# Seven matrix products of the output projection moved ahead of attention's last value products

## The chip, the cores and the metric

The kernel runs on one core of one Trainium2 chip. The metric is the device time of one launch in microseconds (us): the median of three runs before the change is 1370.96 us, the lowest 1369.11, the highest 1371.2. The engines are called PE (TensorE, matrix products), DVE (VectorE), ACT (ScalarE), POOL (GpSimd) and SP (SyncE, which here only issues transfers).

## The reference, cut to what matters

The reference is one block of a hybrid model on 1024 tokens of width 1024: a gated delta rule with 8 heads (`ya`) and a sparse attention with 8 heads (`yb`), merged by two gates. The change concerns the end of attention and the merge:

```
ob = jnp.einsum('bthc,chd->bthd', o_lat, w_uv[l]).reshape(B, T, DSA_W) * jax.nn.silu(zb)
yb = ob @ w_o_dsa[l]
...
ga, gb = jnp.split(jax.nn.sigmoid(gl), 2, axis=-1)
out = (ga * ya + gb * yb) @ w_out[l]
x = x + gate[:, None] * out
return rms_norm(x, final_g)
```

`ga * ya` has been computed and stored earlier in the kernel (`merge_half` in memory). What is left at the end of attention is `ob @ w_o_dsa`, the product with `gb`, the sum, and `@ w_out` with the final normalisation.

## The kernel before, in words

Everything is computed transposed, and every fp32 product is made of three half-precision ones: an operand is held as a high and a low part, and `three` (lines 94, 95, 96) issues hi x hi, hi x lo and lo x hi into one accumulator. "A product" below means such a triple. All 8 PSUM banks of 512 columns are allocated by hand (`g.ps`), and every wait on a semaphore is written out; nothing is scheduled by a planner. Each engine runs its own program in the order in which the code has it.

**Attention** (`phase_attention`) runs over 64 steps, 8 heads times 8 blocks of 128 queries, two steps to a pair, 32 pairs. For step n PE computes `logits(n)`; DVE adds the mask and takes the peak (line 2611), ACT takes the exponential and the high part (2565, 2571), DVE the low part (2622); SP transposes both by a DMA (2433); and three pairs later PE computes `values(n)`, 128x128 products, i + 1 of them for query block i. DVE multiplies the pair's result by the gate (`gate`, 2632) and POOL splits it into high and low (2675, 2677), in place of the queries in `g.q_hi` and `g.q_lo`. The last of POOL's 32 signals, `b_l`, says that `ob` is complete.

**The drain.** After the last logits there are three rounds of the loop left in which PE has only value products (steps 58 and 59, then 60 and 61, then 62 and 63). In front of each, `begin_projection(part)` issues 4, 5 and 5 products of the output projection `ob @ w_o_dsa`: contraction blocks 0 to 6 (heads 0 to 6, which are complete by then) of row block b = 0, both halves of the tokens. Block 7 needs the last head.

**The merge** (`phase_merge`). PE runs `project_blocks`: first seven products (contraction blocks 0 to 6) of row block b = 1, first token half, with no wait; then a wait for all 32 of `b_l`; then sixteen accumulators in turn, t x s x b x half = 2 x 2 x 2 x 2, each ended by its contraction block 7 and a signal `proj`. Three of them have been begun; the others have all 8 products. `w_ready` counts the loads and splits of the 256-wide pieces of `w_o_dsa` (POOL, lines 2235 and 2237), `free` the banks given back. For each accumulator DVE multiplies it by the gate `gb` (2298), adds the stored half (2301), ACT takes the high part (2270) and DVE the low part (2304, signal `lo_ok`). Then PE multiplies by `w_out`, 8 token blocks i, in two column parts of 8 products each. The first token block waits before contraction block k for `lo_ok` to reach 2k + 1, thus before k = 7 for 15 of the 16.

What SP, POOL, ACT and DVE do in the merge begins with `attention_left`, which waits for all of `b_l` and for the last value product (`pv`):

```
def attention_left(engine):
    engine.wait_ge(g.b_l, NT * H // 2)
    engine.wait_ge(g.pv, NT * H // 2)
```

Only behind this wait does SP issue the loads of the merge: two pieces of weights (1 MB each), two blocks of `x`, `final_g`, the gate row (512 KB each), and then, for accumulator n, `gb` (256 KB, line 2204) and the stored half (256 KB, line 2208). The buffers they fill are those that attention has used.

Of the kernel before, what the change touches and what calls it, by code (L numbers as in the profile page):

```python
# [91 lines left out]
def three(pe, out, a_hi, a_lo, b_hi, b_lo, first, last):  # L92

    pe.matmul(out, a_hi, b_hi, start=first, stop=False)  # L94
    pe.matmul(out, a_hi, b_lo, start=False, stop=False)  # L95
    return pe.matmul(out, a_lo, b_hi, start=False, stop=last)  # L96
# [2029 lines left out]
def project_rows(nc, g, s, b, half, k):  # L2126

    n = 4 * s + 2 * b + half
    cols = slice(half * BANK, (half + 1) * BANK)
    at = PROJECT_BANK[n] * BANK  # L2130
    return three(nc.tensor, g.ps[:, at:at + BANK], g.w_hi[:, s, k, b * P:(b + 1) * P], g.w_lo[:, s, k, b * P:(b + 1) * P],
                 g.q_hi[:, k, cols], g.q_lo[:, k, cols], k == 0, k == KD - 1)


def project_blocks(nc, pe, g, w_ready, proj, free):


    for k in range(KD - 1):
        project_rows(nc, g, 0, 1, 0, k)
    pe.wait_ge(g.b_l, NT * H // 2)  # L2140
    for t in range(2):
        for s in range(2):
            pe.wait_ge(w_ready, t * 2 + s + 1)
            for b in range(2):
                for half in range(HALVES):
                    begun = t == s == 0 and (b, half) != (1, 1)
                    pe.wait_ge(free, t * 8 + 4 * s + 2 * b + half + 1)
                    for k in range(KD - 1 if begun else 0, KD):
                        last = project_rows(nc, g, s, b, half, k)
                    last.then_inc(proj, 1)  # L2150


def phase_merge(nc, g, block):

    with ExitStack() as ctx:
# [86 lines left out]
        @block.tensor  # L2242
        def _(pe):
            project_blocks(nc, pe, g, w_ready, proj, free)
            pe.wait_ge(split_ok, 6)
            for i in range(NT):
                if i == 0:
                    pe.wait_ge(free, 20)
                elif i == 1:
                    pe.wait_ge(lo_ok, 16)  # L2250
                else:
                    pe.wait_ge(gate_ok, 2 * i - 2)
                tok = slice(i * P, (i + 1) * P)
                for c0, c1 in PARTS if i == NT - 1 else PARTS[:1] + ((BANK, D),):
                    to = 4 * BANK if c0 == PARTS[2][0] else i % 2 * T + c0
                    for k in range(KD):
                        if i == 0 and c0 == 0:
                            pe.wait_ge(lo_ok, 2 * k + 1)
                        last = three(nc.tensor, g.ps[:, to:to + c1 - c0], m_hi[:, k, tok], m_lo[:, k, tok],
                                     v_hi[:, k, c0:c1], v_lo[:, k, c0:c1], k == 0, k == KD - 1)  # L2260
                    last.then_inc(out_mm, 1)
# [93 lines left out]
def phase_attention(nc, g, block):  # L2355
# [5 lines left out]
    with ExitStack() as ctx:  # L2361
# [27 lines left out]
        N = len(steps)  # L2389
        PAIRS = N // 2  # L2390
        wide = [(i + 1) * P for _, i in steps]
        bank = lambda k: g.ps[:, k * BANK:(k + 1) * BANK]
        two = lambda t, i: t.rearrange("p (i t) -> p i t", t=P)[:, i:NT - i:NT - 1 - 2 * i]
# [48 lines left out]
        def _(pe):  # L2442
# [73 lines left out]
            def begin_projection(part):  # L2516
                pe.wait_ge(b_l, NT // 2 * (2, 5, 7)[part])
                if part == 0:
                    pe.wait_ge(kv_l, 4 * H)
                    pe.wait_ge(g.w_ready, 1)  # L2520
                for k, half in [(k, half) for k in range(KD - 1) for half in range(HALVES)][(0, 4, 9)[part]:(4, 9, 14)[part]]:
                    project_rows(nc, g, 0, 0, half, k)

            for m in range(4):
                piece(m)
            for q in range(PAIRS + 3):
                for n in (2 * q, 2 * q + 1):
                    if n < N:
                        logits(n)
                if q >= PAIRS:  # L2530
                    begin_projection(q - PAIRS)
                for n in (2 * (q - 3), 2 * (q - 3) + 1):
                    if n >= 0:
                        values(n)
                if piece_of(q) is not None:
                    piece(piece_of(q))
                if piece_of(q - 1) is not None:
                    cut(piece_of(q - 1))
# [228 lines left out]
```

## Time and profile before

| | |
|---|---|
| median of three runs | 1370.96 us (1369.11 to 1371.2) |
| time of the profiled execution | 1369.57 us |
| its span, first to last instruction | 1367.8 us |
| PE busy | 1334.2 us (98%) |
| DVE busy | 912.9 us (67%) |
| ACT busy | 718.5 us (53%) |
| POOL busy | 593.7 us (43%) |
| mean granted clock of PE | 0.997 of full speed |

The profile is of one execution, whose time lies 1.4 us under the median. Its times run from the first instruction of the span. PE's matrix products overlap in the array, so that "busy" counts their whole length while the next one starts earlier; the step from one start to the next tells what a product costs in a row of them.

### The profile page before, as it was taken

What the parts mean: (1) busy time and instruction counts of PE and PEld (TensorE: products, weight loads), DVE (VectorE), ACT (ScalarE), POOL (GpSimd) and SP (SyncE); (2) the same over time, 40 slices, a digit from 0 to 9 for tenths busy, and PEclk for the clock granted to TensorE, in tenths of its full rate; (3) what the DMA queues carried; (4) which work ended last, traced back from release to release, by engine and by line L of the source; (5) the groups of instructions that cost most, each with busy time, mean ns of one, the idle gap of its engine ahead of it and who ended that gap; (6) DMA issues with size and microseconds to landing.
All of it is one profiled execution on the core that took longest, in us unless ns stands there. A gap on an engine that the chain in (4) does not pass through costs nothing.

```text
span 1367.8 us, 26191 instructions
## 1 busy us (share of the span) xinstructions
PE 1334.2 (98%) x9966; PEld 803.1 (59%) x9974; DVE 912.9 (67%) x1857; ACT 718.5 (53%) x1490; POOL 593.7 (43%) x653
## 2 busy tenths in 40 slices
PE   6899999999999999999999999999999999999997
PEld 6456994444444456666666666655445777644444
DVE  4889787777432577688788786545733788737544
ACT  4768777786443645556656645333123888701111
POOL 0074677878772434424434423002121688765000
PEclk9999999999999999999999999999999999999999
DMA  9401333333324222323233233335875988985222
GB/s 367 154 9 32 110 95 115 124 109 124 115 71 140 75 79 63 89 64 77 70 98 79 75 98 101 110 104 162 301 253 170 150 162 163 163 275 173 82 92 93
DMA packets 230056, 170.55 MB, mean 125 GB/s; under 512 B 109122, under 2 KB 202154, under 8 KB 228268
## 3 DMA queue, kind: packets, MB, share of 16 engines
q1 hardware_dynamic: 229084, 164.39, 42.7%
q10 hardware_dynamic: 720, 4.46, 0.8%
q8 instruction: 79, 1.29, 0.4%
q14 instruction: 45, 0.37, 0.1%
q0 software_dynamic: 128, 0.03, 0.0%
HBM read 114.40 MB, written 31.15 MB: 106 GB/s over the span
## 4 chain that ended last, share of the span: by engine, by line
PE 54%; POOL 4%; DVE 3%; DMA 3%; issue 2%; ACT 1%; SPq 1%; DVEq 0%; POOLq 0%; ACTq 0%
PE ps L94 15%; PE ps L96 14%; PE ps L95 14%; POOL g_shared L1434 2%; POOL g_shared L1432 1%; DVE g_yq L1674 1%; DMA g_shared<-diagonal_blocks 1%; PE ps L2065 1%; PE ps L1954 1%; DMA g_o<-g_piece 1%; PE ps L2049 1%; PE ps L2044 1%; PE ps L2048 1%; SPq L1321 1%; PE ps L2064 1%
## 5 line engine op out<-in xcount | busy, mean ns | idle before, releaser
L94 PE MATMUL ps<-g_h_hi,g_piece_hi 128*128 128x512 f16 x544 | 207.1, 381 | 1.6 <-PEq L2717 1.6
L95 PE MATMUL ps<-g_h_lo,g_piece_hi 128*128 128x512 f16 x544 | 206.5, 380 | 0.0
L96 PE MATMUL ps<-g_h_hi,g_piece_lo 128*128 128x512 f16 x544 | 206.5, 380 | 0.0
L1432 POOL TENSOR_TENSOR g_shared<-g_shared 128x120 f32<-128x120 f32 (+14 forms) x120 | 56.2, 468 | 174.5 <-DMA g_shared<-diagonal_blocks 164.2
L1042 DVE TENSOR_SCALAR_CACHE_REDUCE a_ada<-a_ada,a_s_all 128x896 bf16<-128x896 f32 (+1 forms) x124 | 113.0, 967 | 1.0
L1674 DVE SCALAR_TENSOR_TENSOR g_yq<-e_raw,g_taps,g_yq 128x1024 f32<-128x1024 f32 x60 | 96.4, 1606 | 22.1 <-ACT g_yq L1496 20.1
L94 PE MATMUL ps<-g_o,g_h_hi 128*128 128x128 f16 (+2 forms) x424 | 100.2, 267 | 3.4 <-DMA g_o<-g_piece 2.7
L96 PE MATMUL ps<-g_o,g_h_lo 128*128 128x128 f16 (+2 forms) x424 | 100.1, 267 | 0.4
L95 PE MATMUL ps<-g_o,g_h_hi 128*128 128x128 f16 (+2 forms) x416 | 97.1, 265 | 0.0
L96 PEld LDWEIGHTS ps<-g_h_hi,g_piece_lo 128*128 128x128 bf16 x544 | 53.2, 98 | 64.3 <-issue 0.2
L94 PEld LDWEIGHTS ps<-g_h_hi,g_piece_hi 128*128 128x128 f16 x544 | 53.3, 98 | 54.4 <-issue 2.0
L95 PEld LDWEIGHTS ps<-g_h_lo,g_piece_hi 128*128 128x128 f16 x544 | 53.3, 98 | 51.3
L1528 ACT ACTIVATE g_shared<-ps,e_s_neg 128x128 f32<-128x128 f32 x56 | 20.6, 367 | 100.4 <-PE ps L2049 100.1
L1434 POOL TENSOR_TENSOR g_shared<-g_shared 128x120 f32<-128x120 f32 (+14 forms) x120 | 59.9, 499 | 9.4
L310 POOL TENSOR_TENSOR a_work<-a_w,a_work 128x512 bf16<-128x512 f32 x48 | 56.5, 1193 | 15.3 <-ACT a_work L738 15.3
L310 POOL TENSOR_TENSOR a_parts<-a_w,a_parts 128x512 bf16<-128x512 f32 x48 | 55.0, 1159 | 13.3 <-ACT a_parts L738 13.3
L1665 DVE TENSOR_TENSOR g_piece_lo<-g_piece,g_piece_hi 128x1024 bf16<-128x1024 f32 x32 | 40.3, 1260 | 27.0 <-ACT g_piece_hi L1583 24.2
L755 ACT ACTIVATE a_ada<-a_ada,a_s_all 128x1024 bf16<-128x1024 f32 (+1 forms) x62 | 57.3, 927 | 0.7 <-DVEq L1064 0.7
L94 PEld LDWEIGHTS ps<-g_o,g_h_hi 128*128 128x128 f16 x424 | 41.4, 98 | 20.7 <-DMA g_o<-g_piece 3.4
L2270 ACT ACTIVATE g_h_hi<-g_arena 128x512 f32 x16 | 10.1, 630 | 80.1 <-DVE g_arena L2301 80.1
L95 PEld LDWEIGHTS ps<-g_o,g_h_hi 128*128 128x128 f16 x424 | 41.5, 98 | 16.1
L2565 ACT ACTIVATE g_o<-g_o,l_top 128x128 f32<-128x128 f32 (+3 forms) x64 | 49.0, 768 | 2.5 <-DVE l_top L2611 2.5
(450 smaller groups left out, 3983.2 us busy)
## 6 DMA issues: line engine op xcount, KB each, us to landing
a_w<-in_w_in SPq DMA_DIRECT2D x17, 1024.0 KB, 6.1
g_piece<-in_w_in SPq DMA_DIRECT2D x34, 512.0 KB, 4.2
channel_gates<-a_ada SPq DMA_DIRECT2D x48, 256.0 KB, 2.2
g_shared<-diagonal_blocks SPq DMA_DIRECT2D x32, 256.0 KB
a_ada<-in_w_ada ACTq DMA_DIRECT2D x4, 1024.0 KB, 9.8
a_x<-in_x SPq DMA_DIRECT2D x8, 512.0 KB, 9.1
delta_gate<-a_ada SPq DMA_DIRECT2D x16, 256.0 KB, 2.6
g_shared<-sums_by_head SPq DMA_DIRECT2D x8, 512.0 KB, 4.1
```

Source lines behind the costliest of these rows:

```text
L94: pe.matmul(out, a_hi, b_hi, start=first, stop=False)
L95: pe.matmul(out, a_hi, b_lo, start=False, stop=False)
L96: return pe.matmul(out, a_lo, b_hi, start=False, stop=last)
L310: nc.gpsimd.tensor_tensor(op_lo[v % 2][:, x], of, op_hi[v % 2][:, x], ALU.subtract).then_inc(w_ready, 1)
L755: nc.scalar.activation(mask[:, g.first[i]:g.first[i + 1]], score[:, g.first[i]:g.first[i + 1]], ACT.Sign, bias=trial[:, 4 + e:5 + e], accu ...
L1042: mark(("count", e), nc.vector.tensor_scalar(spent_of(i), rows_of(i), trial[:, e:e + 1], offset[:, e:e + 1], ALU.is_ge, ALU.add, accum_out ...
L1432: nc.gpsimd.tensor_tensor(part, table[:, j, :, j + 1:BASE], tc[:, :, j:j + 1].broadcast_to([P, NT, left]), ALU.mult).then_inc(sub, 1)
L1434: last = nc.gpsimd.tensor_tensor(tc[:, :, j + 1:BASE], tc[:, :, j + 1:BASE], part, ALU.subtract)
L1528: nc.scalar.activation(n_sb[:, c], at(6 + c, 1), ACT.Copy, scale=(s_neg if i else s_pos)[:, i, h:h + 1]).then_inc(n_ok[c], 1)
L1665: nc.vector.tensor_tensor(w_lo[:, m % 3], w32[:], w_hi[:, m % 3], ALU.subtract).then_inc(w_ready, 1)
L1674: nc.vector.scalar_tensor_tensor(out=y, in0=raw[:, m % 2, PAD - 3 + j:PAD - 3 + j + T], scalar=g.taps[:, tap:tap + 1], in1=y, op0=ALU.mult ...
L2565: nc.scalar.activation(p(n), p(n), ACT.Exp, scale=-1.0, bias=cell(top, n), accum_out=cell(total, n)).then_inc(exp_ok, 1)
```

## The change

Seven products of row block b = 1, first token half, which stood between the last value products and the wait for `b_l`, are issued in the drain instead: contraction blocks 0 to 2 in front of value steps 60 and 61, and blocks 3 to 6 in front of value steps 62 and 63. A wait for all 64 peaks (`top_ok`) stands ahead of the first, since their bank held logits before. In the place they leave, PE now issues seven products of row block b = 1, second token half, which were part of the sixteen accumulators' loop; that accumulator therefore counts as begun. The number of products and all the other engines' programs are the same.

```
@@ project_blocks @@
     for k in range(KD - 1):
-        project_rows(nc, g, 0, 1, 0, k)
+        project_rows(nc, g, 0, 1, 1, k)
     pe.wait_ge(g.b_l, NT * H // 2)
...
-                    begun = t == s == 0 and (b, half) != (1, 1)
+                    begun = t == s == 0
@@ begin_projection @@
                 for k, half in [(k, half) for k in range(KD - 1) for half in range(HALVES)][(0, 4, 9)[part]:(4, 9, 14)[part]]:
                     project_rows(nc, g, 0, 0, half, k)
+                if part == 1:
+                    pe.wait_ge(top_ok, N)
+                for k in ((), (0, 1, 2), (3, 4, 5, 6))[part]:
+                    project_rows(nc, g, 0, 1, 0, k)
```

How it moves PE's instructions. First the place between the five products of the second round of the drain and the value products of step 60 (`g_yq` holds `ob`, `g_shared` the weights, `g_o` the transposed probabilities, `g_h_hi` and `g_h_lo` the values):

```order
 L96 MATMUL ps<-g_yq,g_shared 128x512
+L94 MATMUL ps<-g_yq,g_shared 128x512 [waits l_top_ok]
+L95 MATMUL ps<-g_yq,g_shared 128x512
+L96 MATMUL ps<-g_yq,g_shared 128x512
+L94 MATMUL ps<-g_yq,g_shared 128x512
+L95 MATMUL ps<-g_yq,g_shared 128x512
+L96 MATMUL ps<-g_yq,g_shared 128x512
+L94 MATMUL ps<-g_yq,g_shared 128x512
+L95 MATMUL ps<-g_yq,g_shared 128x512
+L96 MATMUL ps<-g_yq,g_shared 128x512
 L94 MATMUL ps<-g_o,g_h_hi 128x128 [waits l_got,l_kv_l,a_stored0]
```

Nine 512-wide instructions have come in front of step 60, and in the same way twelve in front of step 62. Then PE behind its wait for `b_l` in the merge, at the fourth accumulator:

```order
 L94 MATMUL ps<-g_yq,g_shared 128x512 [waits i_free]
-L95 MATMUL ps<-g_yq,g_shared 128x512
-L96 MATMUL ps<-g_yq,g_shared 128x512
-L94 MATMUL ps<-g_yq,g_shared 128x512
-L95 MATMUL ps<-g_yq,g_shared 128x512
-L96 MATMUL ps<-g_yq,g_shared 128x512
```

The 21 instructions of that accumulator's first seven products are gone from behind the wait; its last product alone stands there now. The seven products in front of the wait are still seven, of the other half.

## Rows read from the trace of the kernel before

**Rows 1.** The page, busy time, share of the span and instructions of each engine

```profile
PE 1334.2 (98%) x9966; PEld 803.1 (59%) x9974; DVE 912.9 (67%) x1857; ACT 718.5 (53%) x1490; POOL 593.7 (43%) x653
```

**Rows 2.** Timeline of PE, drain to output: start, length, instruction, count, [idle before]

```profile
1192.22 0.23 PE L94 MATMUL ps<-g_o,g_h_hi 128*128 128x128 f16 x1 [0.64 <-DMA g_o<-g_piece_hi]
...
1201.39 0.22 PE L94 MATMUL ps<-g_o,g_h_hi 128*128 128x128 f16 x1
...
1202.89 0.38 PE L94 MATMUL ps<-g_yq,g_shared 128*128 128x512 f16 x1
...
1207.43 0.38 PE L94 MATMUL ps<-g_yq,g_shared 128*128 128x512 f16 x1
...
1276.71 0.38 PE L94 MATMUL ps<-g_o,g_h_hi 128*128 128x512 f16 x1
```

**Rows 3.** Weight loads of PE at the first token block: its only wait, 1203 to 1368

```profile
PEld ps L94 <- DVE g_h_lo L2304: 0.3, 1, 0.3
...
1281.19 0.10 PEld L94 LDWEIGHTS ps<-g_o,g_h_hi 128*128 128x128 f16 x1 [0.28 <-DVE g_h_lo L2304]
```

**Rows 4.** Timelines of DVE, POOL and SP behind the last value product

```profile
1203.10 0.42 DVE L2632 TENSOR_TENSOR l_b<-ps,g_o 128x256 f32<-128x256 f32 x1 [4.32 <-PE ps L96]
...
1204.06 0.67 POOL L2677 TENSOR_TENSOR g_yq<-l_b,g_yq 128x256 f16<-128x256 f32 x1
...
1204.76 1.02 SPq L2192 DMA_DIRECT2D g_shared<-in_w_out  x2
...
1208.79 0.43 SPq L2204 DMA_DIRECT2D g_arena<-channel_gates  x1
```

**Rows 5.** Timeline of DVE in the merge

```profile
1218.90 0.69 DVE L2298 TENSOR_TENSOR g_arena<-ps,g_arena 128x512 f32<-128x512 f32 x1 [15.38 <-DMA g_arena<-channel_gates]
1219.68 3.24 DVE L2301 TENSOR_TENSOR g_arena<-g_arena 128x512 f32<-128x512 f32 x1
...
1224.47 0.68 DVE L2298 TENSOR_TENSOR g_arena<-ps,g_arena 128x512 f32<-128x512 f32 x1
...
1227.78 3.55 DVE L2304 SCALAR_TENSOR_TENSOR g_h_lo<-g_arena,g_h_hi 128x512 f32 x1 [0.93 <-ACT g_h_hi L2270]
...
1244.80 0.68 DVE L2298 TENSOR_TENSOR g_arena<-ps,g_arena 128x512 f32<-128x512 f32 x1
...
1277.50 0.69 DVE L2304 SCALAR_TENSOR_TENSOR g_h_lo<-g_arena,g_h_hi 128x512 f32 x1 [0.92 <-ACT g_h_hi L2270]
...
1280.44 0.69 DVE L2304 SCALAR_TENSOR_TENSOR g_h_lo<-g_arena,g_h_hi 128x512 f32 x1 [0.93 <-ACT g_h_hi L2270]
```

**Rows 6.** Timeline of POOL in the merge

```profile
1226.38 4.39 POOL L2237 TENSOR_TENSOR g_shared<-g_shared 128x2048 bf16<-128x2048 f32 x1
...
1253.92 4.39 POOL L2237 TENSOR_TENSOR g_o<-g_shared,g_o 128x2048 bf16<-128x2048 f32 x1
```

**Rows 7.** PE's clock by stretch: stretch, length, busy of each engine, granted clock, DMA

```profile
538.00:539.00 1.00, 1.00 (x7) 1.00 (x7) 0.95 (x3) 0.99 (x1) 0.00 (x0) 0.50 0.05 16
...
541.00:542.00 1.00, 1.00 (x6) 0.45 (x4) 0.70 (x7) 0.59 (x3) 0.00 (x0) 0.79 0.00 0
...
1363.00:1364.00 1.00, 0.00 (x0) 0.00 (x0) 0.00 (x0) 0.00 (x0) 0.00 (x0) 1.00 0.46 174
1364.00:1365.00 1.00, 0.00 (x0) 0.00 (x0) 0.00 (x0) 0.00 (x0) 0.00 (x0) 0.51 0.94 350
```

**Rows 8.** Timeline of PE around these stretches

```profile
525.55 1.95 PE L1990 MATMUL ps<-g_yq 128*128 128x128 f32 x16
...
536.66 1.12 PE L2008 MATMUL ps<-g_arena,g_shared 64*64 64x32 f32 x32 [1.93 <-DVE g_shared L1846]
537.71 3.55 PE L1954 MATMUL ps<-g_yq 128*128 128x128 f32 x16
...
1359.54 0.27 PE L96 MATMUL ps<-g_o,g_h_lo 128*128 128x256 f16 x1
```

**Rows 9.** Timeline of SP, the transposes of steps 62 and 63

```profile
1193.66 1.23 SPq L2433 DMA_TRANSPOSE g_o<-g_piece_lo  x1
1194.99 1.38 SPq L2433 DMA_TRANSPOSE g_o<-g_piece_hi  x1
```

## The prediction, made before the changed kernel was run

> **What bounds the kernel now.** I began with the page's busy times: PE is busy for 98% of the span [rows 1]. So reordering PE's work can only pay where PE waits, and can only cost where another engine then comes too late. Next I read PE's timeline through the drain. There is one gap, 0.64 us, before step 59's value products; it lies ahead of every instruction that the change touches. From 1192.22 on PE runs without a hole: step 62 begins at 1201.39, the seven products of row block 1 at 1202.89, the first accumulator's last product at 1207.43, the first product with `w_out` at 1276.71 [rows 2]. Between the last two lie 321 instructions of 512 columns (9 for three last products, 24 for the fourth accumulator, 96 and 192 for the other twelve), so one costs 69.28 / 321 = 0.2158 us in a row of them. Third, the waits: behind 1203 PE's matmuls are charged with none, and its weight loads with a single one of 0.3 us, at 1281.19, on DVE's line 2304 [rows 3]. That row is small but decides the case. It says that at contraction block 7 of the first token block the low part of the last-but-one accumulator came just in time. The reader should see two tight chains there, PE's own work and DVE's, which end in the same tenth of a microsecond.
>
> Last I followed DVE's chain back, since it starts elsewhere. The last value products let DVE gate (1203.10), POOL split (its last instruction ends at 1204.06 + 0.67 = 1204.73), and 0.03 us later SP issues the merge's first load [rows 4]. The gate `gb` is the fifth kind of load behind it, issued at 1208.79; DVE waits 15.38 us for it and starts at 1218.90 [rows 4, 5]. From then on DVE is never fed late: a round takes 2.94 us alone (1277.50 to 1280.44), 6.78 us where POOL works beside it (three rounds from 1224.47 to 1244.80), and the 15th low part ends at 1280.44 + 0.69 = 1281.13 [rows 5]. PE has no part in this chain except at its head.
>
> **The change, part by part.**
>
> *Seven products removed from behind the wait, seven put into the drain.* 21 instructions x 0.2158 = 4.53 us are spent earlier, and 4.53 us less is left behind the wait. PE's total is unchanged. The gain would be PE's idle time in front of steps 60 to 63, and that is nothing: no gap stands there. The transposes of 62 and 63 were issued at 1193.66 and by 1196.37 [rows 9], and PE found both ready at 1201.39 [rows 2].
>
> *The last value products come later.* Steps 60 and 61 move by 9 x 0.2158 = 1.94 us, steps 62 and 63 by all 4.53 us, so the value products end at about 1207.42 instead of 1202.89.
>
> *The wait for `b_l`.* It moves from 1204.73 to 1209.26. PE still has seven products in front of it, until 1207.42 + 4.53 = 1211.95, so 2.7 us of cover are left, as before. Cost nothing; without these seven it would be some 1.8 us.
>
> *The wait for the peaks.* The last logits have been consumed before step 58's products begin, since their probabilities had to be transposed from them. Cost nothing.
>
> *All that stands behind `attention_left`.* It is queued on SP, POOL, ACT and DVE, and moves by 4.53 us as one block. SP's first load goes out at 1209.3, DVE starts at 1223.4. Nothing in between was waiting for anything else, and POOL, with which DVE collides, is delayed by the same amount, so I keep the pattern of long and short rounds. The 15th low part then ends at 1281.13 + 4.53 = 1285.66.
>
> *What PE finds.* PE comes to the 15th low part when it did before, at about 1281.2, and now waits until 1285.7: **4.5 us** (from 0, if DVE's chain catches up, to 5.5, if transfers or POOL slip by one more microsecond). The other places where the shift could show have room. The second weight piece: POOL ends it at 1226.38 + 4.39 = 1230.77 [rows 6], now 1235.30, and PE wants it after 129 instructions, at 1207.43 + 27.84 = 1235.27. That is a wait of about 0.1 us, inside the 4.5, since it only brings PE nearer to DVE. The first bank is given back at 1218.90 + 0.69 = 1219.59 [rows 5], now 1224.1, and is also wanted at 1235.27. The last weights are split at 1258.31 [rows 6], now 1262.8, and wanted at 1276.71. Behind the first token block PE's work is 48 x 0.2158 = 10.4 us for each block, and all that it feeds is late by the same amount. Nothing gives the 4.5 us back.
>
> *The clock.* A PE that stands still for 4.5 us may fall to its lower clock. In this trace the granted clock was 0.50, which is 1.2 of 2.4 GHz, from 538.0 to about 541.4, after a gap of 1.93 us and 1.12 us of small 64x64 products [rows 7, 8]; after the last product (end 1359.81) it was still 1.00 until 1364 and 0.51 behind it, so 4.2 us of standing still were enough [rows 7, 8]. 16 fp32 products took 3.55 us in the low spell and 1.95 us at full clock [rows 8]: a spell costs at most 1.6 us. Part of it may pass while PE is waiting; the least I set at 0.6 us, and I take 1.1, the middle. The Trainium skill ("TensorE: Matmul & The Clock Gate", Part 1) says that the throttled state is the default and that activity releases it, and its section on oscillation speaks against this change: a wait long enough is paid a second time by cold products behind it. By that rule the sum is 5.6 us, without it 4.5. The trace's two falls agree with it, though neither shows what a wait of this length does before dense work.
>
> **Sum.** 4.5 + 1.1 = 5.6 us. The profiled execution, 1369.57 us with a span of 1367.8, would become 1375.2; it lies 1.4 us under the median of the runs. To the median I add the same: 1370.96 + 5.6 = **1376.5 us**, +0.4%. About 0.2%, 2.7 us, is what a measurement of this kernel can tell from no change.
>
> **The rivals.**
>
> *The wait alone, clock kept.* For it: the wait of 4.5 us is hardly longer than the 4.2 us of the tail, at whose end the clock had only just fallen, and PE is at full work on both sides of it. Against: the spell at 538 came after a gap of less than half that length [rows 7, 8]. Time 1370.96 + 4.5 = 1375.5 us. Chance 0.32.
>
> *DVE catches up: no change.* In DVE's chain the rounds beside POOL lose 6.78 - 2.94 = 3.84 us each; lines 2301 and 2304 took 3.24 and 3.55 us where they met a POOL subtraction of 4.39 us [rows 5, 6], against 0.69 us alone. Both chains are restarted by landing transfers, each in its own time. If they land so that one subtraction runs while DVE is waiting, or reading the product from PSUM, DVE wins back 3.84 us and the delay is 0.7 us: 1371.7 us. It decides from a slip of POOL against DVE of about 2 us on. For it: the losses are large and differ from round to round. Against: both start from the same signal, and the same order of loads follows. Chance 0.11. The Trainium skill ("SBUF — State Buffer", "Who interferes with whom") says that a DVE instruction with two SBUF inputs and a POOL instruction that reads SBUF lock each other out for a whole instruction, whoever comes first; line 2298, whose one input is in PSUM, stays at 0.68 to 0.69 us, as the rule has it. It leaves both outcomes open.
>
> *The cover in front of step 62 pays.* If in most executions the transposes land later than in this one, 4.5 us more of work in front of them hides a wait that the profile does not show. It would have to exceed 4.5 + 2.7 us to be told as faster. Nothing in the rows is that late; just past the bound the time would be 1370.96 - 2.9 = 1368.1 us. Chance 0.03.
>
> *More than the sum.* The clock stays low for a second spell, or POOL meets DVE once more: + 3 us, 1379.5 us. Chance 0.07.
>
> **How the numbers follow.** The forecast, wait and clock, has 0.47. Slower by over 0.2%: 0.47 + 0.32 + 0.07 less a few hundredths for a partial catch-up, 0.84; within 0.2%: 0.13; faster: 0.03. The range takes in the wait with and without the clock and the half of a catch-up below them, and ends under the second spell: 1372.8 to 1378.8. The forecast's own range is 1375 to 1378.
>
> **What would show it.** PE: no new gap before 1235, value products ended near 1207.4. SP's first load at 1209.3, DVE's first 2298 at 1223.4, its 15th 2304 ending at 1285.7. One wait of PE on line 2304 of about 4.4 us at 1281, then, or not, some products at a step of about 0.43 us and a granted clock of 0.50. The span ends at about 1373.4. I am wrong if PE has a gap in front of step 62 in the profile before that I have overlooked, if DVE starts its rounds at 1219 in spite of the later signal, if its 15th low part ends before 1283, or if the time is lost elsewhere, at `b_l` or at the second weight piece.

## The result, and the profile after

The changed kernel is slower: 1376.01 us median of six runs (1374.08 to 1378.08), against 1369.76 us for six runs of the kernel before (the three of the table ahead of the prediction are among them). The ratio is 1.0047 with a 95% interval of 1.0036 to 1.0058, so 4.9 to 7.9 us. The profiled execution took 1375.34 us and its span 1373.5 us, 5.7 us more than before. PE is busy for 2.5 us more than before, which is the time that some instructions took longer (the eight more matrix instructions in this row are most likely records that the trace of before lacks, since the weight loads are 9974 in both):

```profile
PE 1336.7 (97%) x9974; PEld 803.8 (59%) x9974; DVE 913.2 (66%) x1857; ACT 719.0 (52%) x1490; POOL 595.8 (43%) x653
```

Single runs of these kernels spread over several microseconds (the 26 runs of before in the first group of experiments over 7), and much of that arises ahead of the drain: in the profiles below the first value product of step 59 starts anywhere from 1190.66 to 1196.75. I therefore measure, beside the runs, one **stretch**: from that instruction to the end of the span. Before it is 1367.8 - 1192.22 = 175.58 us [rows 2], after it is 1373.5 - 1191.95 = 181.55 us, 5.97 us more. The kernel before and the four of the experiments in which PE waits for nothing behind step 59 have stretches of 175.51 to 175.58 us, so that without waits it repeats to 0.1 us.

PE's timeline of the changed kernel (start, length, instruction, count, idle time before) at the places of [rows 2, 3]:

```profile
1191.95 0.23 PE L94 MATMUL ps<-g_o,g_h_hi 128*128 128x128 f16 x1 [0.63 <-DMA g_o<-g_piece_hi]
...
1207.16 0.38 PE L94 MATMUL ps<-g_yq,g_shared 128*128 128x512 f16 x1
...
1280.79 0.38 PE L96 MATMUL ps<-g_o,g_h_lo 128*128 128x512 f16 x1
1285.32 0.39 PE L94 MATMUL ps<-g_o,g_h_hi 128*128 128x512 f16 x1 [4.16 <-DVE g_h_lo L2304]
...
1289.18 0.38 PE L95 MATMUL ps<-g_o,g_h_hi 128*128 128x512 bf16 x1
```

The gap before step 59 is what it was (0.63 against 0.64 us), no other follows until 1280, and then there is one of 4.16 us, at the contraction block 7 of the first token block, on DVE's line 2304. In the table of waits it is the only one of its matrix instructions:

```profile
PE ps L94 <- DVE g_h_lo L2304: 4.2, 1, 4.2
```

The chain that PE waits for, on the timelines of SP and DVE (compare [rows 4, 5]):

```profile
1209.03 1.02 SPq L2192 DMA_DIRECT2D g_shared<-in_w_out  x2
...
1223.04 0.69 DVE L2298 TENSOR_TENSOR g_arena<-ps,g_arena 128x512 f32<-128x512 f32 x1 [15.25 <-DMA g_arena<-channel_gates]
...
1284.58 0.69 DVE L2304 SCALAR_TENSOR_TENSOR g_h_lo<-g_arena,g_h_hi 128x512 f32 x1 [0.93 <-ACT g_h_hi L2270]
```

Counted from the start of step 59, the first load is 4.54 us later than before (17.08 against 12.54), DVE's first round 4.41 us (31.09 against 26.68), and the end of the 15th low part 4.41 us (93.32 against 88.91). DVE's chain, from its first round to the 15th low part, takes 62.23 us in both kernels: the block behind `b_l` has moved as a whole.

The last part is the clock. The columns are the stretch, its length, the busy times of PE, weight loads, DVE, ACT and POOL, the granted clock, and the transfers. First the kernel before, then the changed one:

```profile
1280.00:1285.00 5.00, 5.00 (x25) 2.24 (x24) 2.68 (x4) 0.91 (x2) 0.00 (x0) 1.00 0.01 3
1285.00:1290.00 5.00, 4.95 (x24) 2.26 (x24) 2.45 (x2) 0.04 (x1) 0.00 (x0) 1.00 0.00 0
```

```profile
1284.00:1285.00 1.00, 0.00 (x0) 0.00 (x0) 0.42 (x1) 0.41 (x1) 0.00 (x0) 1.00 0.00 0
1285.00:1286.00 1.00, 0.68 (x3) 0.36 (x4) 0.96 (x3) 0.00 (x0) 0.00 (x0) 0.84 0.00 0
...
1288.00:1289.00 1.00, 1.00 (x4) 0.42 (x3) 0.21 (x1) 0.00 (x0) 0.00 (x0) 0.50 0.00 0
1289.00:1290.00 1.00, 1.00 (x6) 0.39 (x4) 0.00 (x0) 0.00 (x0) 0.00 (x0) 0.95 0.00 0
```

PE is back at work at 1285.32, and only then, at about 1285.7, does the clock go to 0.50 (1.2 of 2.4 GHz), until about 1289.1. Ten instructions from 1285.32 to 1289.18 took 3.86 us instead of 10 x 0.2158 = 2.16: 1.70 us. The wait itself delays PE by 1285.32 - 1281.01 = 4.31 us (1281.01 is one step of 0.2158 us behind the start at 1280.79). Together 6.0 us, which is the whole of the stretch's 5.97. That is one execution: of the six runs the fastest, 1374.08 us, has a mean granted clock of 0.998 and the others 0.994 to 0.996, so the clock may not have fallen in all of them.

### The profile page after: what moved, and what is told of

It is laid out like the page before. It is cut to its first block, busy times and chain, and to the rows that moved or that the text cites. A ratio compares the mean times of both kernels' runs of the same rounds, so it can differ in the third digit from the quotient of the medians.

```text
span 1373.5 us, 26199 instructions
## 1 busy us (share of the span) xinstructions
PE 1336.7 (97%) x9974; PEld 803.8 (59%) x9974; DVE 913.2 (66%) x1857; ACT 719.0 (52%) x1490; POOL 595.8 (43%) x653
## 4 chain that ended last, share of the span: by engine, by line
PE 55%; DVE 3%; DMA 2%; POOL 2%; issue 2%; ACT 2%; SPq 1%; DVEq 0%; ACTq 0%; POOLq 0%
PE ps L94 15%; PE ps L96 14%; PE ps L95 14%; POOL g_shared L1432 1%; PE ps L2065 1%; PE ps L1954 1%; DVE g_yq L1674 1%; POOL g_shared L1434 1%; PE ps L2049 1%; PE ps L2044 1%; PE ps L2048 1%; PE ps L2064 1%; PE ps L1990 1%; DMA g_o<-g_piece 1%; DVE g_arena L2301 1%
## 5 line engine op out<-in xcount | busy, mean ns | idle before, releaser
L94 PE MATMUL ps<-g_o,g_h_hi 128*128 128x128 f16 (+2 forms) x424 | 100.8, 268 | 7.8 <-DVE g_h_lo L2304 4.2
L95 PE MATMUL ps<-g_o,g_h_hi 128*128 128x128 f16 (+2 forms) x424 | 100.7, 268 | 0.0
L2270 ACT ACTIVATE g_h_hi<-g_arena 128x512 f32 x16 | 10.1, 630 | 84.5 <-DVE g_arena L2301 84.5
```

## The experiments

My theory: the change makes nothing slower on PE. It delays the last value products, with them `b_l`, with that the loads of the merge and DVE's chain, which had no room; and the wait then costs a second time in clock. The rivals: the products' order costs by itself (banks, the added wait), or DVE's chain was not at its limit, or the clock's part is not real. None of the edits below changes a value that is used. Edits move the numbers of lines: DVE's 2298, 2301 and 2304 of the kernel before have others in some of these kernels.

| kernel | stretch, us | against before | runs: ratio to before (95% interval) |
|---|---|---|---|
| before | 175.58 | | |
| changed | 181.55 | +5.97 | 1.0047 (1.0036 to 1.0058) |
| three ahead | 177.57 | +1.99 | 1.0003 (0.9988 to 1.0017) |
| five ahead | 182.15 | +6.57 | 1.0029 (1.0017 to 1.0040) |
| fourteen ahead | 186.72 | +11.14 | 1.0063 (1.0043 to 1.0083) |
| changed, the wait filled | 180.09 | +4.51 | 1.0027 (1.0015 to 1.0040) |
| changed, weights and gates early | 175.56 | -0.02 | 1.0006 (0.9991 to 1.0020) |
| changed, gates early | 175.54 | -0.04 | 0.9985 (0.9971 to 0.9999) |
| changed, weights early | 175.51 | -0.07 | 0.9995 (0.9984 to 1.0007) |
| before, weights and gates early | 175.54 | -0.04 | 0.9991 (0.9980 to 1.0001) |
| changed, one gate in front | 180.50 | +4.92 | 1.0045 (1.0030 to 1.0059) |

The experiments ran on three chips, each beside runs of the kernel before on its own (medians 1370.77, 1370.29 and 1370.96 us), and the ratios refer to those. The runs carry the spread from ahead of the drain, so that their intervals are 3 to 5.5 us wide; the stretch is of one execution each, and where the clock falls it depends on the execution. Both are given, and where they differ (three, five and fourteen ahead) the text says what is left.

### Three products ahead instead of seven

```
     project_blocks:
-    for k in range(KD - 1):
-        project_rows(nc, g, 0, 1, 1, k)
+    for k, half in ((3, 0), (4, 0), (5, 0), (6, 0), (0, 1), (1, 1), (2, 1)):
+        project_rows(nc, g, 0, 1, half, k)
...
-                    for k in range(KD - 1 if begun else 0, KD):
+                    for k in range((3 if (b, half) == (1, 1) else KD - 1) if begun else 0, KD):
...
     begin_projection:
-                for k in ((), (0, 1, 2), (3, 4, 5, 6))[part]:
+                for k in ((), (0, 1, 2), ())[part]:
```

> Three products of row block 1 (9 instructions, 1.94 us) stand ahead of the last value products instead of seven; still seven stand between these and the wait for b_l. Late chain (mine): SP's first load of the merge goes out 1.9 us later than in the kernel before (1206.7 against 1204.8), PE waits about 1.9 us at the first token block's contraction block 7, and a wait that short before dense work leaves the clock at 1.00, so the time is the kernel before + 1.9 us (0.14%), not + 2.7 (three sevenths of the change's cost). Rival, the order of the products itself costs (banks, the wait for the peaks): most of the 6 us stays, + 4 us or more. Rival, the clock falls at any wait: + 3.6 us.

PE's waits and its clock in this kernel:

```profile
PE ps L94 <- DVE g_h_lo L2304: 1.9, 1, 1.9
```

```profile
1282.00:1287.00 5.00, 3.15 (x15) 1.28 (x14) 3.14 (x5) 1.26 (x2) 0.00 (x0) 1.00 0.01 3
1287.00:1292.00 5.00, 4.95 (x24) 2.25 (x24) 1.69 (x2) 0.00 (x0) 0.00 (x0) 1.00 0.00 0
```

A wait of 1.9 us at the same place, the clock at 1.00 throughout, the stretch 1.99 us longer: nine instructions are 1.94 us. The wait for the peaks and the new bank are in this kernel as they are in the change, and the 0.05 us that are left say that they cost nothing. The medians of the runs differ by 1.2 us and the interval (1.6 us faster to 2.3 us slower) holds the 1.94 as well as nothing; alone they would not settle it.

### Fourteen products ahead

```
     begin_projection:
+                if part == 2:
+                    for k in range(KD - 1):
+                        project_rows(nc, g, 0, 1, 1, k)
...
     project_blocks:
-    for k in range(KD - 1):
-        project_rows(nc, g, 0, 1, 1, k)
```

> All fourteen products of row block 1 (both halves) stand ahead of the last value products, none is left behind them. Late chain: the value products end 9.06 us later than in the kernel before; PE waits at b_l for about 1.8 us (the cover is gone), then 7.3 us at the contraction block 7, together 9.1 us, and with one spell at the lower clock of 1.7 us the time is the kernel before + 10.8 us. If DVE's chain made up for lateness when it is later still, it would be under + 8. If PE's own order decided and not the loads, it would be about + 6 as with seven, plus 1.8 at b_l.

All of PE's gaps on its timeline behind step 59:

```profile
1214.31 0.39 PE L94 MATMUL ps<-g_yq,g_shared 128*128 128x512 f16 x1 [1.73 <-POOL g_yq L2682]
...
1240.79 0.39 PE L94 MATMUL ps<-g_yq,g_shared 128*128 128x512 f16 x1 [2.99 <-POOLq L2238]
...
1291.23 0.39 PE L94 MATMUL ps<-g_o,g_h_hi 128*128 128x512 f16 x1 [2.61 <-DVE g_h_lo L2302]
```

and the stretches in which the clock falls and stays low, two for each of the last two gaps:

```profile
1241.00:1242.00 1.00, 1.00 (x5) 0.41 (x4) 0.96 (x3) 0.00 (x0) 1.00 (x1) 0.69 0.07 25
1242.00:1243.00 1.00, 1.00 (x4) 0.38 (x3) 1.00 (x1) 0.00 (x0) 0.98 (x1) 0.50 0.55 162
...
1292.00:1293.00 1.00, 1.00 (x6) 0.39 (x4) 0.50 (x1) 0.37 (x1) 0.00 (x0) 0.79 0.00 0
...
1294.00:1295.00 1.00, 1.00 (x3) 0.30 (x2) 0.11 (x1) 0.00 (x0) 0.00 (x0) 0.50 0.00 0
```

The total of this execution is as expected (11.1 against 10.8 us); the runs give less, +8.6 us with an interval of 5.9 to 11.4. How it is made up is not as expected: I had put 7.3 us at the contraction block 7. The wait for `b_l` is there (1.73 us, the cover gone). But 2.99 us are waited for at the piece of `w_o_dsa` that the prediction calls the second weight piece. There it had found 0.03 us for seven products (1235.30 against 1235.27); the same sum for fourteen, 1239.83 against 1235.27 + 1.8, gives 2.8, and the expectation left it out. The clock fell behind both longer waits, each fall costing 1.7 us. The total is right all the same, because DVE's chain sets when PE goes on at the contraction block 7 (the 15th low part ends 98.49 us behind step 59, 9.6 us later than before): the earlier wait and the first fall only shorten the last wait, and one fall is left behind it.

### The wait filled with products

```
+FILL = 18
...
+                            if k == KD - 1:
+                                for _ in range(FILL):
+                                    nc.tensor.matmul(bank(5), m_hi[:, 0, tok], v_hi[:, 0, c0:c1], start=True, stop=True)
                             pe.wait_ge(lo_ok, 2 * k + 1)
```

> The changed kernel, with 18 extra 512-wide products (3.9 us) into a PSUM bank that is free at that time, whose results are not used, just ahead of the first token block's wait for the 15th low part. They leave DVE's chain as it is and keep PE at work. Late chain plus clock: the wait shrinks to about 0.4 us, the granted clock stays 1.00 over 1280 to 1295, and the time falls by the clock's share alone, 1.7 us, to the kernel before + 4.4 us. If the spell at the lower clock is not caused by the wait, or costs nothing, the time stays at + 6 us; if the extra products delay PE past DVE, + 5 or more with a step of 0.216 us.

PE's timeline and clock:

```profile
1280.57 4.05 PE L2263 MATMUL ps<-g_o,g_h_hi 128*128 128x512 f16 x18
1284.98 0.39 PE L94 MATMUL ps<-g_o,g_h_hi 128*128 128x512 f16 x1 [0.36 <-DVE g_h_lo L2310]
```

```profile
1280.00:1285.00 5.00, 4.63 (x23) 1.91 (x22) 3.12 (x6) 1.26 (x2) 0.00 (x0) 1.00 0.00 0
1285.00:1290.00 5.00, 4.95 (x23) 2.29 (x25) 1.91 (x3) 0.63 (x1) 0.00 (x0) 1.00 0.01 3
```

DVE's chain comes as late as in the changed kernel, and PE goes on 0.36 us after the 18 extra instructions, 4.41 us later than if it had had neither them nor a wait. The clock stays at 1.00 and the stretch falls from 181.55 to 180.09 us. Against before, +4.5 is the wait; the remaining 1.5 of the change's 6.0 is the clock's. The runs point the same way: +0.27% against +0.47%, though the two intervals overlap. In the profiled executions, useless work put into the wait saved a quarter of what the change costs.

### The loads issued early

```
     SP, phase_merge:
-            attention_left(sp)
...
+            sp.wait_ge(g.w_ready, 2)
+            sp.wait_ge(g.kv, 4 * H)
             load(0)
             load(1)
+            for n in range(4):
+                gates(n)
+            attention_left(sp)
```

`gates(n)` issues the gate and the stored half of accumulator n, which the loop then leaves out for n < 4. Their buffers have held the latent keys and their weights, which PE last reads in its 32nd key and value piece (`kv`).

> The changed kernel, PE's order untouched. SP issues the first two weight pieces and the gates and stored halves of accumulators 0 to 3 directly behind attention's last transpose, once their buffers are free (PE is done with the latent keys, POOL with the weights), instead of behind b_l. Late chain: DVE starts its rounds at about 1213 instead of 1223, as soon as the first accumulator is done, its 15th low part ends at about 1276, PE waits nowhere, and the whole cost is gone: the kernel before, within 0.5 us. If the order of PE's products costs by itself, + 6 us stays. If the earlier loads meet the last transposes, a gap appears in front of step 62 or 63 and the time is + 0.5 to + 2 us.

SP's first load of the merge and DVE's first round (its timeline):

```profile
1195.36 1.09 SPq L2190 DMA_DIRECT2D g_shared<-in_w_out  x2
```

```profile
1211.54 0.69 DVE L2308 TENSOR_TENSOR g_arena<-ps,g_arena 128x512 f32<-128x512 f32 x1 [4.87 <-PE ps L96]
```

DVE now waits for PE's first accumulator and not for a load, PE has no gap behind step 59, and the stretch is that of before to 0.02 us, with PE's order as in the change. This is the run that decides: the order of the products costs nothing, what hangs on it does.

Two halves of this edit were run apart, the gates alone and the weights alone:

> The changed kernel; of the loads only the gates and stored halves of accumulators 0 to 3 are issued behind the last transpose, the weight pieces stay behind b_l. Late chain, with DVE's start as what counts: DVE starts at about 1213, its 15th low part is done before PE wants it, PE waits at most 0.3 us at the second weight piece: the kernel before + 0 to 0.4 us, stretch from step 59 to the end 175.6 to 176. If POOL's splits behind b_l were the real limit (through DVE's slow rounds beside them), DVE would start early and yet end late, + 2 us or more.

> The changed kernel; only the two weight pieces (2 MB) are issued behind the last transpose, gates and stored halves stay behind b_l. Their way is then free of 2 MB: the first gate lands about 5 us earlier (1218 instead of 1223), POOL starts at once at 1209. Late chain: DVE's 15th low part at about 1280 instead of 1285.3, in time for PE at 1281: the kernel before + 0 to 0.5 us. If the loads' issue on SP and not their bytes delays the gate, it lands at 1222 and + 3 us or more stays.

DVE's first round in the first and in the second of them:

```profile
1211.36 0.69 DVE L2307 TENSOR_TENSOR g_arena<-ps,g_arena 128x512 f32<-128x512 f32 x1 [4.87 <-PE ps L96]
```

```profile
1221.52 0.69 DVE L2298 TENSOR_TENSOR g_arena<-ps,g_arena 128x512 f32<-128x512 f32 x1 [10.50 <-DMA g_arena<-channel_gates]
```

Either one is enough: PE has no gap behind step 59 in either, and both stretches are those of before. With the weights alone DVE starts 26.33 us behind step 59, as in the kernel before (26.68), since 2 MB less lie in front of its gate. The gate lands 4.76 us earlier than in the change. SP issues it 2.1 us earlier (1.0 us for the issue of the two pieces, 1.0 us because SP stands 0.82 us at the loads of `x` instead of 1.85), and from its issue to its landing it takes 7.45 us instead of 10.12. So the issue of the pieces alone is 1 us of it, and the rest goes with the bytes in front. The runs of the first come out 0.15% faster than before, but its stretch does not; I take that for the spread ahead of the drain.

Either is enough, but only just. The 15th low part in the run with both early, with the gates alone and with the weights alone:

```profile
1275.88 0.69 DVE L2314 SCALAR_TENSOR_TENSOR g_h_lo<-g_arena,g_h_hi 128x512 f32 x1 [0.93 <-ACT g_h_hi L2280]
```

```profile
1278.43 0.69 DVE L2313 SCALAR_TENSOR_TENSOR g_h_lo<-g_arena,g_h_hi 128x512 f32 x1 [0.93 <-ACT g_h_hi L2279]
```

```profile
1282.68 0.69 DVE L2304 SCALAR_TENSOR_TENSOR g_h_lo<-g_arena,g_h_hi 128x512 f32 x1 [0.93 <-ACT g_h_hi L2270]
```

It ends 85.73, 88.46 and 88.18 us behind step 59, and PE wants it at 89.06. With the gates alone DVE starts 10.4 us earlier than in the change (20.70 against 31.09) and ends only 4.9 us earlier: more of its rounds run beside POOL, which lengthens them, as in [rows 5].

The same early loads in the kernel before, where PE waits for nothing:

> The kernel before, with the early loads of e4_loads_early (weights, gates and stored halves of accumulators 0 to 3 issued behind the last transpose instead of behind b_l). Late chain: PE waits nowhere behind step 59 in the kernel before, so DVE's chain gets about 10 us of room and the time does not move: within 0.5 us, the stretch from step 59's first value product to the end 175.6 us. If the 0.3 us wait of the weight load in the trace of before is larger in other executions, the runs come out up to 1 us faster. If moving the loads helps by itself and not only by curing the change, it would be several us faster.

Stretch 175.54 us, ratio 0.9991 with 1 just inside the interval. Loading earlier is no gain of its own.

### One gate in front of the weights

```
+GATES_FIRST = 1
...
+            for n in range(GATES_FIRST):
+                sp.dma_start(gb[:, n], g.sig_dram[2 * D:2 * D + P, n * BANK:(n + 1) * BANK]).then_inc(gb_in[n], 16)
+                sp.dma_start(m1[:, n], g.m_dram[0:P, n * BANK:(n + 1) * BANK]).then_inc(m_in[n], 16)
             load(0)
             load(1)
```

> The changed kernel, all loads still behind b_l, but the gate and the stored half of accumulator 0 are issued ahead of the two weight pieces. Late chain: DVE can do its first round at about 1213 instead of 1223 and begins the second when the second gate lands, at about 1224 instead of 1228.6, so the 15th low part comes 3 to 4.5 us earlier; the two weight pieces land about 1.3 us later, so PE waits 1 to 1.5 us at the second weight piece. Together the kernel before + 1.3 to 2.3 us, clock at 1.00. If the start of DVE's rounds were not what counts, + 6 us stays; if POOL's later pieces set the end, + 7.

The loop leaves these two loads out. This one missed. SP's timeline, then DVE's second round and its 15th low part, then PE's two gaps:

```profile
1211.11 1.06 SPq L2195 DMA_DIRECT2D g_shared<-in_w_out  x2
1212.22 4.41 SPq L2203 DMA_DIRECT2D g_arena<-in_x  x2
```

```profile
1227.83 0.69 DVE L2306 TENSOR_TENSOR g_arena<-ps,g_arena 128x512 f32<-128x512 f32 x1 [10.88 <-DMA g_arena<-channel_gates]
1228.55 3.29 DVE L2309 TENSOR_TENSOR g_arena<-g_arena 128x512 f32<-128x512 f32 x1
...
1286.41 0.69 DVE L2312 SCALAR_TENSOR_TENSOR g_h_lo<-g_arena,g_h_hi 128x512 f32 x1 [0.93 <-ACT g_h_hi L2278]
```

```profile
1238.17 0.39 PE L94 MATMUL ps<-g_yq,g_shared 128*128 128x512 f16 x1 [1.76 <-POOLq L2248]
...
1287.16 0.39 PE L94 MATMUL ps<-g_o,g_h_hi 128*128 128x512 f16 x1 [2.85 <-DVE g_h_lo L2312]
```

The first round was early, as meant, but the second gate landed 17.6 us behind the first load (1227.83 against 1210.27), where in the changed kernel the first gate landed 14.0 us behind it (1223.04 against 1209.03). I had allowed 1.3 us for the half megabyte in front; it was 3.6 us, and the weights are as late (POOL starts 8.9 us behind `b_l` and not 5.4). For the second gate it is all in the issue: SP stood 4.41 us at the two loads of `x` instead of 1.85, and from its issue to its landing the gate took 10.2 us, as in the change (10.1). The transfers ran slower meanwhile. Here is one microsecond, about three behind the first load, in the changed kernel and then in this one:

```profile
1212.00:1213.00 1.00, 1.00 (x7) 0.41 (x6) 0.00 (x0) 0.00 (x0) 0.00 (x0) 1.00 1.08 383
```

```profile
1213.00:1214.00 1.00, 1.00 (x6) 0.42 (x5) 0.10 (x1) 0.00 (x0) 0.00 (x0) 1.00 0.76 214
```

The last number is GB/s. Why they were slower is open.

Of the two waits of PE the first is near what I expected (1.76 us against 1 to 1.5). The second is the miss. DVE's second round starts 34.63 us behind step 59, 2.0 us earlier than in the change (36.65), and yet the 15th low part ends 0.6 us later than there (93.90 against 93.32): DVE meets POOL at other moments and loses 2.6 us more beside it, 3.29 us for line 2309 where the same addition took 1.66 in the change. The two gaps make 4.6 of the 4.92 us, the clock stayed at 1.00 in this execution.

### Five products ahead

Contraction blocks 3 and 4 stand ahead of step 62, blocks 5 and 6 are left behind it, together with five of the other half:

```
     project_blocks:
-    for k in range(KD - 1):
-        project_rows(nc, g, 0, 1, 1, k)
+    for k, half in ((5, 0), (6, 0), (0, 1), (1, 1), (2, 1), (3, 1), (4, 1)):
+        project_rows(nc, g, 0, 1, half, k)
...
-                    for k in range(KD - 1 if begun else 0, KD):
+                    for k in range((5 if (b, half) == (1, 1) else KD - 1) if begun else 0, KD):
...
     begin_projection:
-                for k in ((), (0, 1, 2), (3, 4, 5, 6))[part]:
+                for k in ((), (0, 1, 2), (3, 4))[part]:
```

The wait should lie between those of three and seven.

> Five products of row block 1 (15 instructions, 3.24 us) ahead of the last value products, seven behind them. Late chain: PE waits 3.1 us for the 15th low part. The clock: 1.9 us of waiting left it at 1.00 with three ahead, 4.2 us made it fall with seven; here it falls in some or most executions, so the stretch from step 59 to the end is 178.8 us without the fall and 180.5 with it, the runs + 3.2 to + 4.9 us. If the fall cost nothing, + 3.2 in all of them.

PE's timeline, and its clock:

```profile
1289.80 0.61 PE L94 MATMUL ps<-g_o,g_h_hi 128*128 128x512 f16 x1 [3.86 <-DVE g_h_lo L2304]
...
1294.89 0.40 PE L94 MATMUL ps<-g_o,g_h_hi 128*128 128x512 f16 x1
```

```profile
1288.00:1289.00 1.00, 0.00 (x0) 0.00 (x0) 0.12 (x1) 0.63 (x1) 0.00 (x0) 0.55 0.00 0
...
1294.00:1295.00 1.00, 1.00 (x4) 0.41 (x3) 0.00 (x0) 0.00 (x0) 0.00 (x0) 0.54 0.00 0
```

The wait was 0.8 us longer than the expected 3.1 (half a microsecond of it is the first gate, which landed 14.67 us behind the first load and not 14.14 as before), and the clock was low from about 1288.1 to 1294.9, twice as long as in the change. The 12 instructions behind the wait took 5.09 instead of 2.59 us. So this execution lost more to the clock (2.5 us) than the one with seven ahead (1.7 us), and its stretch is longer. It is not a typical execution: its 1380.67 us are the slowest of the seven runs, whose median is 1376.2. The ratio, +0.29% or 4.0 us, lies between the two expected values, +3.2 and +4.9 us, and its interval, 2.3 to 5.5 us, holds both. How often the clock falls after such a wait can't be told from these runs.

### Early loads, and the drain's gaps filled

With the merge's loads early, nothing hangs on `b_l` any more, and products can be moved to where PE does wait: before steps 57 and 59. Two stand ahead of steps 56 and 57, two plus two of row block 1 ahead of 58 and 59.

```
-                pe.wait_ge(b_l, NT // 2 * (2, 5, 7)[part])
+                pe.wait_ge(b_l, NT // 2 * (2, 2, 5, 7)[part])
...
-                ...[(0, 4, 9)[part]:(4, 9, 14)[part]]:
+                ...[(0, 2, 4, 9)[part]:(2, 4, 9, 14)[part]]:
...
-                for k in ((), (0, 1, 2), (3, 4, 5, 6))[part]:
+                for k in ((), (0, 1), (2, 3), (4, 5, 6))[part]:
...
-                if q >= PAIRS:
-                    begin_projection(q - PAIRS)
+                if q >= PAIRS - 1:
+                    begin_projection(q - PAIRS + 1)
```

> Early loads as in e4_loads_early, and the drain's two real gaps covered: two products stand ahead of steps 56 and 57 (a gap of 1.2 us is there in before), two plus two of row block 1 ahead of 58 and 59 (a gap of 0.64 us), the rest as in the change. With all that hung on b_l taken off the path, PE's waiting in front of steps 57 and 59 should go: 1.8 us less than the kernel before, 0.13%, about at the limit of what the runs can tell; in the profile both gaps are under 0.2 us and the stretch from DVE's last peak to the end is 178.3 us instead of 180.1. If the transposes come later because PE's work between the logits delays them, the gaps stay and so does the time.

The last peak of DVE, the point from which this kernel is measured since work was moved ahead of step 59, first in the kernel before and then here:

```profile
1186.95 0.81 DVE L2611 CUSTOM_DVE_ANT_0 g_o<-ps,g_h_lo 128x640 f32<-128x640 f32 x1
```

```profile
1189.19 0.81 DVE L2625 CUSTOM_DVE_ANT_0 g_o<-ps,g_h_lo 128x640 f32<-128x640 f32 x1
```

and PE's timeline before step 59:

```profile
1194.20 0.23 PE L94 MATMUL ps<-g_o,g_h_hi 128*128 128x128 f16 x1 [0.38 <-DMA g_o<-g_piece_hi]
```

The gap of 1.2 us before step 57 is gone, that before 59 fell from 0.64 to 0.38. From the start of the last peak to the end it is 179.2 us (1368.4 - 1189.19) against 180.85 before (1367.8 - 1186.95), 1.6 us less where 1.8 was expected. In the four runs with early loads alone this stretch is 180.73 to 180.85 us, so the 1.6 us are more than its spread. The runs give 1368.31 against 1370.29 us, ratio 0.9986 (0.9975 to 0.9997). By themselves they would not show it: the gates alone, which save nothing in the stretch, came out at 0.9985.

## Why the prediction was right, point by point

- **No gain in the drain.** Right. Behind step 59 no gap was there to fill, before or after; the one in front of it stayed at 0.63 us.
- **The last value products 4.53 us later, `b_l` covered.** Right: `b_l`'s first user, SP, is 4.54 us later from step 59 on, and PE shows no wait there. With the cover taken away (fourteen ahead) the wait was 1.73 us, where the prediction had put 1.8.
- **The block behind `attention_left` moves rigidly.** Right: 4.41 us at DVE's start and at the 15th low part, so the rival in which DVE catches up fell. In three and fourteen ahead it did not catch up either. POOL was delayed together with DVE here; where DVE was moved against POOL (one gate in front, gates early) the time lost beside POOL changed by 2.6 and 5.5 us. One reading in this part was inexact: the 3.24 us of line 2301 met a subtraction of 4.07 us (1218.30), not one of 4.39.
- **The wait of 4.5 us at the contraction block 7.** Right in place, 0.2 us too large: 4.31.
- **The clock, 1.1 us.** That a wait is paid twice was right, the term was too small: 1.7 us by PE's instructions, 1.5 by the run in which the wait was filled. I took the middle between 0.6 and 1.6 because part of the low spell would pass during the wait. It did not: the clock fell 0.4 us after PE had resumed, so that the spell lay wholly on work. The upper end was wrong too; five ahead lost 2.5 us. The Trainium skill ("TensorE: Matmul & The Clock Gate", "HAM oscillation — how this bites in real kernels") says that the clock is throttled during a long wait and the work behind it starts cold. The trace agrees that the wait of 4.16 us is paid a second time, by 1.7 us; that the work starts cold it shows for five ahead, not here, where the clock was at 1.00 when PE resumed.
- **The sum.** 4.31 + 1.70 = 6.0 us where 4.5 + 1.1 = 5.6 was written; the medians of the runs differ by 6.25. That 1376.5 is only 0.5 us off the measured 1376.01 is partly luck: the median of before came down from 1370.96 to 1369.76 us with more runs, and the sum was too small by about half of that. The time alone could not tell the forecast from the rival without the clock's part (1375.5): 1376.01 lies between them. The granted clock and the filled wait tell them apart.
- **The second weight piece, 0.1 us.** The name was wrong: it is the third load of the merge and the first of `w_o_dsa` there. The two in front of it are pieces of `w_out`, which PE wants only from 1276 on, and POOL splits them first. The time was right: the piece was split at 1234.92, and only a weight load shows it, PE starting 0.02 us late. With fourteen ahead the wait there was 2.99 us: there are two deadlines close together, and with seven only the later one counts. The weight load with seven ahead:

```profile
1235.01 0.10 PEld L94 LDWEIGHTS ps<-g_yq,g_shared 128*128 128x128 f16 x1 [0.35 <-POOLq L2240]
```

## What to carry to other kernels

An engine that never waits can still hold the start signal of everything behind it: before moving its work ahead of a signal, follow what the signal releases (here the merge's loads) to where it is next waited for, and compare the two arrival times; a wait of 0.3 us in the trace said that there was no room. Cut such a signal into what each follower really needs: loads whose buffers are free should not wait for the last result. And price a PE wait of several microseconds at more than its length: here 4.3 us cost 6.0.

## What the runs showed of the hardware that I had not expected

The clock can fall after the wait is over, and the spell differs in length. After waits of 4.16 us (changed kernel) and 2.99 and 2.61 us (fourteen ahead) the clock was still at full speed when PE resumed and fell 0.4, 0.6 and 1.35 us later, for about 3.4 us each time; in the wait of 3.86 us (five ahead) it fell 2.2 us after the last instruction had ended and stayed low for 6.8 us, although PE was busy for five of them. After 1.9 us (three ahead), and after 1.76 and 2.85 us (one gate in front), it did not fall. So a wait of 2.85 us cost no more than its length and one of 2.61 us did; the length alone does not decide.

And two small transfers in front of large ones cost more than their bytes in one execution: 0.5 MB ahead of the weights delayed what came behind by 3.6 us, where at the 383 GB/s of the changed kernel in its microsecond from 1212 they would have taken about 1.4 (an estimate).
